# An eleventh weight unit, single buffers for three rows of the expert pairs, and a new order of gate and PLE steps on ScalarE

**Profiler page.** How to read it: one execution, slowest core, us unless ns; L and a number is a source line. 1 busy time by engine, 2 the same in 40 slices (tenths; PEclk the granted TensorE clock), 3 DMA queues, 4 the chain that set the end, 5 groups by cost and what they waited for, 6 DMA issues and landing times.

```text
span 816.8 us, 11528 instructions
## 1 busy us (share of the span) xinstructions
PE 727.6 (89%) x4754; PEld 537.1 (66%) x4754; DVE 323.8 (40%) x645; ACT 284.7 (35%) x508; POOL 111.7 (14%) x132
## 2 busy tenths in 40 slices
PE   3999999999889999998999987999998787868993
PEld 3877777975677887877877864555554444433882
DVE  4323342555456565665432461111211111124465
ACT  7322434147483764754502300110111011035274
POOL 0000010034140102117320020111111010000000
PEclk9999999999999999999999988999999999998997
DMA  9233231110003100000081696999999999996002
GB/s 317 74 104 103 80 128 51 52 53 27 1 1 147 61 1 2 1 9 2 1 353 70 248 422 262 413 421 419 419 418 420 421 421 420 412 397 272 1 26 77
DMA packets 42117, 153.71 MB, mean 188 GB/s; under 512 B 5968, under 2 KB 20048, under 8 KB 29008
## 3 DMA queue, kind: packets, MB, share of 16 engines
q1 hardware_dynamic: 37456, 144.49, 44.9%
q0 software_dynamic: 4608, 8.46, 2.7%
HBM read 148.77 MB, written 12.62 MB: 198 GB/s over the span
## 4 chain that ended last, share of the span: by engine, by line
PE 61%; ACT 9%; DVE 9%; DMA 8%; SPq 7%; issue 5%; DVEq 0%; POOL 0%; POOLq 0%; ACTq 0%
PE psum L1543 11%; PE psum L1820 9%; SPq L612 6%; PE psum L1726 5%; PE psum L1836 4%; DMA arena<-w_in 4%; PE psum L1676 3%; PE psum L1539 3%; DMA arena<-gate_w_in 3%; PE psum L1904 2%; PE psum L1762 2%; PE psum L1623 2%; PE psum L1646 2%; ACT L828 2%; ACT parts L889 1%
## 5 line engine op out<-in xcount | busy, mean ns | idle before, releaser
L1820 PE MATMUL psum<-arena 128*64 128x256 f32 x1024 | 122.5, 398 | 16.8 <-DMA arena<-w_in 15.8
L1543 PE MATMUL psum<-parts 128*128 128x512 f32 x528 | 126.2, 398 | 3.5 <-DVE parts L1179 2.2
L1820 PEld LDWEIGHTS psum<-arena 128*64 128x64 f32 x1024 | 77.5, 144 | 66.0 <-issue 19.8
L1543 PEld LDWEIGHTS psum<-parts 128*128 128x128 f32 x528 | 99.7, 190 | 29.0 <-issue 8.4
L1836 PE MATMUL psum<-arena 128*64 128x512 f32 x256 | 58.5, 598 | 8.5 <-ACT arena L1020 8.5
L1018 ACT ACTIVATE arena<-psum,arena 128x256 f32<-128x256 f32 x16 | 7.6, 475 | 166.2 <-PE psum L1820 166.2
L1376 DVE SCALAR_TENSOR_TENSOR arena<-psum,arena 128x256 f32<-128x256 f32 x16 | 7.7, 484 | 134.3 <-ACT arena L1018 134.3
L1174 DVE TENSOR_TENSOR parts<-arena,parts 128x2048 fp32r<-128x2048 f32 x13 | 29.8, 2293 | 61.0 <-ACT parts L889 61.0
L1252 DVE COPY_PREDICATED arena<-arena,psum 128x512 f32<-128x512 uint32 x40 | 29.4, 736 | 48.8 <-PE psum L1646 40.0
L828 ACT ACT_TABLE_LOAD x37 | 47.5, 1283 | 1.4 <-PEq L1977 0.7
L1904 PE MATMUL psum<-parts 128*128 128x512 f32 x192 | 46.5, 403 | 1.4 <-DVE parts L1433 1.4
(11 more groups left out here) (251 smaller groups left out, 1091.2 us busy)
## 6 DMA issues: line engine op xcount, KB each, us to landing
arena<-w_in SPq DMA_DIRECT2D x64, 1024.0 KB, 23.6
arena<-w2e_in SPq DMA_DIRECT2D x32, 1024.0 KB, 24.3
arena<-w_in_in SPq DMA_DIRECT2D x13, 1024.0 KB, 5.6
arena<-w_out_in SPq DMA_DIRECT2D x2, 2048.0 KB, 10.8
arena<-gate_w_in SPq DMA_DIRECT2D x4, 1024.0 KB, 21.5
arena<-y_rows SPq DMA_DIRECT2D x8, 512.0 KB, 9.6
arena<-x_in SPq DMA_DIRECT2D x4, 512.0 KB, 5.0
arena<-bias_in SPq DMA_DIRECT2D x8, 256.0 KB, 2.8
```

Source lines behind the costliest of these rows:

```text
L1543: ins = pe.matmul(zb, w[:, n % 2, k, c:c + P], h[:, k, :], start=first, stop=last)
L1820: ins = pe.matmul(bank(2 + s)[64 * e:64 * e + 64, m * DE:(m + 1) * DE], x_slot_t[s][:, k, 64 * e:64 * e + 64], unit(i, m)[:, e, k, :], sta ...
```

**Starting point.**

| what | value |
|---|---|
| time, median of three runs | 819.36 us (817.32 to 820.76) |
| profiled execution, own time / span | 818.58 us / 816.8 us |
| granted TensorE clock, mean | 0.969 |
| TensorE matmul busy | 727.6 us (89%) |
| VectorE / ScalarE / GpSimd busy | 323.8 / 284.7 / 111.7 us |
| L1820 matmuls (w1, w3), 1024 | 122.5 us busy, 16.8 us idle before, 15.8 of them until weights land |
| L1836 matmuls (w2), 256 | 58.5 us busy, 8.5 us idle before, all until ScalarE L1020 |
| w1 and w3 loads, 1,024 KB each | 23.6 us median from issue to landing |
| chain that ended last | PE 61%, ACT 9%, DVE 9%, DMA 8%, SyncE's queue 7%, issue 5% |

**Task.**

```python
for gi in range(N_GROUPS):                      # 4 groups of 8 experts
    h_gate = jnp.einsum('td,edf->tef', t, w1[gi])       # 1024 -> 256
    h_up = jnp.einsum('td,edf->tef', t, w3[gi])
    hid = jax.nn.silu(h_gate) * h_up * combine[:, gi, :, None]
    out = out + jnp.einsum('tef,efd->td', hid, w2[gi])  # 256 -> 1024
h = h + out
gate = jax.nn.sigmoid(rms_norm(h, norm_ple_w[i]) @ ple_gate_w[i] + ple_gate_b[i])
h = h + gate * (p[i] @ ple_proj_w[i])           # p: 512 x 256
return rms_norm(h, final_norm_w)
```

**Change tried.** The ring gets an eleventh home, and the load of unit 10 is issued once `routed` shows the choices. `x_slot_t`, `y_slot`, `hid` and `hid_t` have one buffer each, with waits for the reader before; the second gathered row lies over the router's table, so its clearing and gather wait for the weights. The buffers of the tail move, with the waits of their loads, and ScalarE takes the two turned PLE rows first and then one gate row and one PLE product in turn. The uses of the single buffers in the `if_over` branches of VectorE and TensorE change likewise and are cut here.

```diff
@@ -209,7 +209,9 @@
         hot_pos = col(2 * NT * NE, 2, NT, NE)
         pos = col(2 * NT, 2, NT)
         fits = col(2 * NT, 2, NT)
+        assert used[0] >= XW
         w_main = col(2 * NT, 2, NT)
+        w_over = col(NT * NE, NT, NE)
         over_u = col(1, dtype=U32)
         over_rows = col(1)
         w_col = col(NT)
@@ -229,41 +231,40 @@
         slot_hot = grid(76, 2, NT, P)
 
 
-        UNIT_HOME = (120, 136, 152, 168, 60, 0, 16, 32, 88, 104)
+        UNIT_HOME = (120, 136, 152, 168, 60, 0, 16, 32, 88, 104, 191.8125)
         NUNIT = len(UNIT_HOME)
 
         def unit(i, m):
 
             return grid(UNIT_HOME[(3 * i + m) % NUNIT], 2, *((KD, DE), (KD, DE), (KE, D))[m])
-        x_slot = [grid(184, XW), grid(184 + XW / 256, XW)]
-        x_slot_t = [grid(192.125, KD, P), grid(196.125, KD, P)]
-        y_slot = [grid(76, D), grid(200.125, D)]
-        hid = [grid(204.25, DE), grid(205.25, DE)]
-        hid_t = [grid(206.25, KE, P), grid(48 + (K_LEVEL + 512) / 256, KE, P)]
-        zeros = const[:, K_LEVEL:K_LEVEL + 512]
-        y_tok = grid(16, NT, 2, D)
-
-
-        over_feat = grid(120, NT, KD, P)
-        over_in = grid(136, NT, D)
-        over_w1 = grid(16, KD, DE)
-        over_w3 = grid(24, KD, DE)
-        over_w2 = grid(32, KE, D)
-        w_over = hot_pos[:, 0]
+        x_slot = [grid(184, XW), grid(80, XW)]
+        x_slot_t = grid(48 + K_LEVEL / 256, KD, P)
+        y_slot = grid(76, D)
+        hid = grid(184 + XW / 256, DE)
+        hid_t = grid(185 + XW / 256, KE, P)
+        zeros = const[:, K_MASK:K_MASK + 256]
+        y_tok = grid(152, NT, 2, D)
+
+
+        over_feat = grid(0, NT, KD, P)
+        over_in = grid(16, NT, D)
+        over_w1 = grid(152, KD, DE)
+        over_w3 = grid(160, KD, DE)
+        over_w2 = grid(168, KE, D)
         assert used[0] <= 2048
 
 
-        ple_wp = grid(104, KE, D)
-        ple_p = grid(112, NT, PLE)
-        ple_pt = grid(116, KE, T)
-        ple_proj = grid(184, NT, D)
-        gate_b = grid(76, D)
-        final_w = grid(200.125, D)
-        gate_w = [grid(b, KD // 2, D) for b in (120, 136)]
-        gate_hi, gate_lo = ([part_at(b, KD * D // 2).rearrange("p (k n) -> p k n", k=KD // 2) for b in pair] for pair in ((152, 168), (60, 0)))
-        n3_hi, n3_lo = (part_at(b, NT * D).rearrange("p (t k n) -> p t k n", t=NT, k=KD) for b in (120, 136))
-        gate = [grid(16, D), grid(20, D)]
-        out_rows = [grid(24, D), grid(28, D)]
+        ple_wp = grid(60, KE, D)
+        ple_p = grid(68, NT, PLE)
+        ple_pt = grid(72, KE, T)
+        ple_proj = grid(136, NT, D)
+        gate_b = grid(184, D)
+        final_w = grid(48 + K_LEVEL / 256, D)
+        gate_w = [grid(b, KD // 2, D) for b in (0, 16)]
+        gate_hi, gate_lo = ([part_at(b, KD * D // 2).rearrange("p (k n) -> p k n", k=KD // 2) for b in pair] for pair in ((32, 104), (191.8125, 120)))
+        n3_hi, n3_lo = (part_at(b, NT * D).rearrange("p (t k n) -> p t k n", t=NT, k=KD) for b in (0, 16))
+        gate = [grid(152, D), grid(156, D)]
+        out_rows = [grid(160, D), grid(164, D)]
 
         token_rows = nc.dram_tensor("token_rows", (T, XW), F32, kind="Internal").ap()
         y_rows = nc.dram_tensor("y_rows", (2 * T, D), F32, kind="Internal").ap()
@@ -333,7 +334,7 @@
         router_in = sem("router_in")
         route_mm = sem("route_mm")
         routed = sem("routed")
-        CHOICES, SLOTS, OVERFLOWS = 1, 2, 4
+        CHOICES, SLOTS, OVERFLOWS, WEIGHTS = 1, 2, 4, 5
         route_diff = sem("route_diff")
         route_exp = sem("route_exp")
         slot_tok_ready = sem("slot_tok_ready")
@@ -631,6 +632,8 @@
             sp.wait_ge(route_mm, 1)
             sp.wait_ge(ss2_done, NT)
             load(8)
+            sp.wait_ge(routed, CHOICES)
+            load(10)
 
             for u in range(NUNIT, 3 * NPAIR):
                 i, m = divmod(u - NUNIT, 3)
@@ -639,17 +642,18 @@
                 else:
                     sp.wait_ge(down_mm, 2 * i + 2)
                 load(u)
-            sp.wait_ge(up_mm, 2 * NPAIR - 5)
+            sp.wait_ge(up_mm, 2 * NPAIR - 6)
             sp.dma_start(ple_p, a["p"].rearrange("(n p) f -> p n f", p=P)).then_inc(ple_in, 16)
             sp.dma_start(ple_wp, a["ple_wp"].rearrange("(p k) n -> p k n", k=KE)).then_inc(ple_in, 16)
-            sp.wait_ge(up_mm, 2 * NPAIR - 4)
+            sp.wait_ge(down_mm, 2 * NPAIR - 6)
             for q in range(KD // 2):
                 if q == KD // 4:
-                    sp.wait_ge(down_mm, 2 * NPAIR - 4)
+                    sp.wait_ge(up_mm, 2 * NPAIR - 5)
                 half, row = divmod(2 * q, KD // 2)
                 sp.dma_start(gate_w[half][:, row:row + 2, :], a["gate_w"].rearrange("(p k) n -> p k n", k=KD)[:, 2 * q:2 * q + 2, :]).then_inc(gate_w_in[q], 16)
+            sp.wait_ge(down_mm, 2 * NPAIR - 4)
             sp.dma_start(h_res, token_rows.rearrange("(n p) d -> p n d", p=P)[:, :, 0:D]).then_inc(res_in, 16)
-            sp.wait_ge(y_out[0], 16 * (NPAIR // 2))
+            sp.wait_ge(hid_ready, NPAIR - 1)
             sp.dma_start(gate_b, a["gate_b"].to_broadcast([P, D])).then_inc(rows_b_in, 16)
             with if_over(sp):
                 sp.wait_ge(down_mm, 2 * NPAIR)
@@ -782,8 +786,7 @@
             pool.wait_ge(yr_ready, NP)
             chain(pool.memset(zeros, 0.0))
             pool.wait_ge(route_mm, 1)
-            for s in range(2):
-                chain(pool.memset(x_slot[s], 0.0))
+            chain(pool.memset(x_slot[0], 0.0))
 
             def gather(i):
 
@@ -796,17 +799,19 @@
                 pool.wait_ge(y_lo, i + 1)
                 pool.wait_ge(y_hi, i + 1)
                 pool.sem_inc(gather_go, 1)
-                pool.indirect_dma_start(y_rows, bass.IndirectOffsetOnAxis(ap=slot_dest[:, i:i + 1], axis=0), y_slot[i % 2], None,
+                pool.indirect_dma_start(y_rows, bass.IndirectOffsetOnAxis(ap=slot_dest[:, i:i + 1], axis=0), y_slot, None,
                                         bounds_check=2 * T - 1, oob_is_err=False).then_inc(y_out[i % 2], 16)
 
             pool.wait_ge(rows_out, 16 * (NT + 1))
             pool.wait_ge(slot_tok_ready, 2)
-            for i in range(2):
-                gather(i)
+            gather(0)
+            pool.wait_ge(routed, WEIGHTS)
+            chain(pool.memset(x_slot[1], 0.0))
+            gather(1)
             with if_over(pool):
-                for n in range(2):
-                    pool.dma_start(y_rows.rearrange("(n p) d -> p n d", p=P)[:, :, n * 512:(n + 1) * 512], zeros.unsqueeze(1).to_broadcast([P, 2 * NT, 512])).then_inc(y_cleared, 16)
-                pool.wait_ge(y_cleared, 32)
+                for n in range(4):
+                    pool.dma_start(y_rows.rearrange("(n p) d -> p n d", p=P)[:, :, n * 256:(n + 1) * 256], zeros.unsqueeze(1).to_broadcast([P, 2 * NT, 256])).then_inc(y_cleared, 16)
+                pool.wait_ge(y_cleared, 64)
             for i in range(NPAIR):
                 if i + 2 < NPAIR:
                     pool.wait_ge(hid_ready, i + 1)
@@ -1015,13 +1020,17 @@
 
                 s = i % 2
                 act.wait_ge(up_mm, 2 * i + 2)
-                act.activation(hid[s], bank(2 + s)[:, 0:DE], ACT.Silu, scale=x_slot[s][:, D:D + 1]).then_inc(silu_ready, 1)
+                if i:
+                    act.wait_ge(hid_mm, i)
+                act.activation(hid, bank(2 + s)[:, 0:DE], ACT.Silu, scale=x_slot[s][:, D:D + 1]).then_inc(silu_ready, 1)
                 act.wait_ge(hid_mm, i + 1)
-                act.activation(hid_t[s], bank(4)[:, 0:2 * P].rearrange("p (k t) -> p k t", k=KE), ACT.Copy).then_inc(hidt_ready, 1)
+                if i:
+                    act.wait_ge(down_mm, 2 * i)
+                act.activation(hid_t, bank(4)[:, 0:2 * P].rearrange("p (k t) -> p k t", k=KE), ACT.Copy).then_inc(hidt_ready, 1)
                 act.wait_ge(down_mm, 2 * i + 1)
-                if i >= 2:
-                    act.wait_ge(y_out[s], 16 * (i // 2))
-                act.activation(y_slot[s][:, 0:512], bank(5), ACT.Copy).then_inc(y_lo, 1)
+                if i:
+                    act.wait_ge(y_out[1 - s], 16 * ((i + 1) // 2))
+                act.activation(y_slot[:, 0:512], bank(5), ACT.Copy).then_inc(y_lo, 1)
 
             def gate_part(q):
 
@@ -1031,20 +1040,20 @@
                 for k in (2 * q, 2 * q + 1):
                     half, row = divmod(k, KD // 2)
                     act.activation(gate_hi[half][:, row, :], gate_w[half][:, row, :], ACT.Copy, scale=vec[:, V_PLE + k:V_PLE + k + 1]).then_inc(gw_hi_ready, 1)
+                    ple(range(KE + k, KE + k + 1))
 
             for i in range(NPAIR):
                 expert(i)
+            ple(range(KE))
             for q in range(KD // 2):
                 gate_part(q)
-                ple(range(2 * q, 2 * q + 2))
-            ple(range(KD, PLE_STEPS))
             with if_over(act):
                 with act.Fori(0, NE) as e:
                     for t in range(NT):
                         act.wait_ge(over_mm, over_up(e, t))
```

(30 more changed lines are left out.)

**Outcome.** The edit saved 0.97% of the run time.

| what | before | after |
|---|---|---|
| time, median of seven runs each, on one chip | 819.03 us | 810.82 us |
| ratio of the times, 95% interval | | 0.9903 (0.9882 to 0.9924) |
| profiled execution, span | 816.8 us | 809.6 us |
| first pair's products start | 497.91 us | 497.90 us |
| last pair's w3 products start (its last w1/w3 unit is in) | 717.00 us | 711.86 us |

The change gains 7.9 us by the ratio (6.2 to 9.7). In the two traces it is 7.2 us of span: 5.1 up to the last w3 products, 2.4 between them and the turn, and 0.4 lost behind it. That last stretch took 64.1 to 65.3 us in the eight profiled kernels of this document, so the 0.4 us are no finding.

What follows compares the result with a forecast made beforehand. The bound was taken to alternate: TensorE paces the first expert pairs, then the weight stream at 419 GB/s. The terms summed as 819.4 - 5.0 - 4.6 = 809.8 us, range 804.5 to 815.5.

Steps and rivals of the forecast that it cites:

- The first term: Weight stream: the eleventh unit, 2,048 KB, fills the empty queues at 500 to 505 us; later arrivals one unit earlier, -5.0 us.
- The second: Tail: turned PLE copies first let TensorE turn near 742.7 us, 9.6 us earlier, 4.6 us beyond the weight stream's gain.
- Single rows cost nothing: Expert pairs: scatter landing of 8.5 us median plus about 2.5 us copies and issue stays below a 12.6 us pair.
- the slowdown that was priced: Expert pairs: 12.5 us scatters make a 15.0 us loop, sixteen pairs take 240 us, not 229; kernel ends near 826 us.
- ScalarE's series: Tail: eight turns of a 1.09 us gate row and a 0.60 us copy make 13.6 us, ending near 738 us.

**Why the prediction was right, and which term was mis-sized.**

The forecast was 809.8 us, range 804.5 to 815.5, made of two terms, -5.0 us for the weight stream and -4.6 us for the tail. Measured were 810.82 us and a ratio of 0.9903 to the kernel before. The first term and the mechanism of the gain were right: it measured 5.1 us. The second measured 2.4 us in the traces, half of what was forecast. The forecast gain of 9.6 us still lies within the interval of the runs, 6.2 to 9.7 us, which is wide beside such terms; their middle is 7.9 us, and the spans of the two traces differ by 7.2.

**The main cause: one unit of weights moves while the queues stood empty.** Between 500 and 505 us the queues moved 3 GB/s before and 244 after. The stream then runs at 419 GB/s until the end of the experts, so a 2,048 KB unit taken out of it is 5.0 us. From the load that the first half of the first pair's products releases to the last pair's w3 products it is 212.66 us before and 207.67 after. With the unit's load issued at that release, eleven homes and all else kept, it was 212.64 us again and the kernel took 815.84 us, 0.9984 of the kernel before. So the eleventh home matters only in that it lets one load start early: depth as such gave nothing here, where the stream is saturated.

**Single rows cost nothing: right.** The forecast set a loop of about 11 us (landing of the scatter plus copies) against pairs of 12.6 us. With the single rows alone on the kernel before, the first pairs kept 12.63 us, the stretch of the stream behind them took 212.81 us (212.66 before), and the ratio was 1.0009 (0.9991 to 1.0026). The scatters' longest landing was 14.6 us before and 12.8 with the change; the slowdown that was priced in case landings of that size held up every pair didn't come.

**The tail: the mis-sized term.** The forecast had VectorE start its adding near 740 us and the turn near 742.7; they came at 742.00 and 744.76. The step that failed is the sentence that VectorE starts there "since the residual and the scattered rows also have to land": it gave the landing no duration of its own and let it come 7.3 us earlier than before. It comes earlier by the stream's 5.1 us and hardly more (VectorE's start moved from 747.29 to 742.00). A smaller part is ScalarE's series, forecast to end near 738 us: its last gate row ended at 739.61, and VectorE was done with that row at 740.92, so 1.08 us of the miss of 2 us are the wait for the rows. It would have given no more had it ended in time: in all eight profiled kernels, the one before included, VectorE starts this adding 30.1 to 30.3 us after the last pair's w3 products, whatever ScalarE does, and whether the rows' loads are issued 19.6 or 21.5 us after them. Already before, ScalarE's order cost VectorE next to nothing (30.29 us, the last 0.15 of them behind its own last gate row).

What the new order gives is TensorE's: its PLE products used to end at 749.90 us and its turn came 2.43 us of "issue" after that, 5.04 us after VectorE's start; now it comes 2.76 us after it. That is 2.3 of the 2.4 us. With the old order put back in the changed kernel the same gap was 5.70 us, 4.34 of them "issue", and the time 813.74 us; the new order alone on the kernel before gave 2.4 us in its trace and a ratio of 0.9984 (0.9957 to 1.001), too little for ten runs to tell. With the old order in place the PLE products took 17.15 us before, after 4.37 us without work and with a granted clock of 0.66 from 730 to 740 us, and 14.08 us with the single rows alone; with the new order they took 14.00 in every trace. So the order's worth is 1.4 to 3.0 us, by which of the old order's traces it is measured from.

**What the landing hangs on** is shown by the traces, and not by a run that shortens it. Cutting ScalarE's copies to an eighth left w3 to turn at 32.86 us (32.90 with the change) and only lengthened VectorE's wait from 1.08 to 3.16 us. Loading the first tile's rows alone left it at 32.84 us. So neither ScalarE, nor the scatter's round trip, nor the other tiles' loads end the wait.

A load lands in sixteen parts, and the traces hold the time of each. Of the 32 parts of the first tile's two loads, 28 were in by 737.86 us with the change; the last four came at 738.56, 739.84, 740.61 and 741.88, and VectorE started at 742.00. The last part of the residual, queued before them, had landed at 738.09 and that of the gate's bias row at 739.34, and from there the last parts follow one another every 1.25 to 1.27 us. That reads as one late sixteenth which works through what was queued earlier, in order, with the first tile's rows at its end. In all eight traces that last part is in 29.95 to 30.07 us after w3, whenever the loads were issued. An estimate gives the same: from the last w2 unit to the first tile's rows 11,264 KB are loaded and two pairs' rows of 512 KB each scattered, together 30.0 us at 419 GB/s. While those rows were awaited alone, 0.13 and less of the DMA engines' time was busy, as much as two of sixteen would make. The Trainium skill, "DMA: Bandwidth & Descriptors", section "Latency and other measured facts", tells of two of the sixteen engines as usually slower than the others in traces. The share of 0.13 agrees in the number of engines; which two they are no view here shows. That the wait would shorten if less were queued ahead of these rows wasn't tried.

**What to carry to other kernels.**

Look for a stretch in which a saturated stream hasn't begun yet and its queues are empty: each buffer whose load fits into it is worth its full transfer time (5.0 us here), and buffers that only serve rows with slack may pay for it (here four single rows at no cost). Give every wait of the stage behind its own duration before you add a gain: once the engine's work is reordered, the next wait takes over, here a load that lands behind all that was queued before it. Add up those bytes: an earlier issue behind a full queue brought nothing. And measure distances between two marks of the same trace where the start of the stage wanders by more than the effect.

**What the runs showed of the hardware.**

- A stream at 419 GB/s repeats to 0.5 us over 212 us: 212.64 to 212.81 us in the four kernels with the same bytes behind the mark, 207.67 to 208.15 in the four with one unit fewer.
- At the end of that stream the sixteen parts of one load lay far apart: those of the residual's load landed between 724.62 and 738.09 us with the change, fourteen of them by 732.77.
- The last pair's w2 products took 3.65 us in some traces and 5.35 in others, without a pattern (5.35 with the change, with the moved unit issued late, with the old order put back and with single buffers alone; 3.65 before, with the new order alone, with the short copies and with tile 0 loaded first). From 710 to 720 us of the changed kernel's trace the granted clock was 0.91, so part of it stood at the lower level, 1.2 GHz; TensorE had waited before it, 0.92 us for the unit and about 1 us each for VectorE and ScalarE. With the new order the turn came 32.8 to 33.0 us after w3 either way, so these 1.7 us were in the slack of the landing.
- With the old order the turn came later than its rows and its engine were ready: 2.43 us of "issue" behind the last PLE product before, 4.34 with the old order put back, 4.56 with the single rows alone. The rows had been added at 749.90, 745.96 and 745.89 us, the turns came at 752.33, 749.05 and 747.51. In each of the three a 16 KB packet of an instruction queue starts 2.6 us before the turn (at 749.74, 746.40 and 744.90 us). Between products and turn stands the branch for overfull experts, which isn't taken into its body here. The Trainium skill, "Runtime: NRT & Kernel Launch", section "Instruction fetch mechanics", says that a taken branch to a target outside the fetched pages waits for a fetch. The packets agree with it; no run here took the branch away, so that this is the cause is not shown. With the change the packet starts at 742.15 us, TensorE has had no product since 739.66, and the turn at 744.76 comes 0.16 us behind its rows, so next to nothing is lost to it.
